# Routing tail with its power ahead of the scatters and a second PSUM bank, and a final stage unrolled with projections and biases first

### Which function is being tuned?

```python
h = h + hybrid_mixer(rms_norm(h, g_attn[i]), ...)          # ends with mixed @ w_out
h = h + moe(rms_norm(h, g_moe[i]), ...)
gate = jax.nn.sigmoid(rms_norm(h, g_ple[i]) @ w_ple_gate[i])
h = h + gate * (p[i] @ w_ple_proj[i])
return rms_norm(h, g_final)
...
# in moe():
logits = xf.astype(jnp.float32) @ w_router.astype(jnp.float32) + b_router.astype(jnp.float32)
top_vals, top_idx = lax.top_k(logits, TOP_K)
gates = jax.nn.softmax(top_vals, axis=-1)
...
return act @ w2[e] + b2[e]
...
out = jnp.zeros((n, d), y.dtype).at[row_tok].add(y * row_w.astype(y.dtype)[:, None])
```

### What does the change do?

In the mixer's tail the squares, the mean and the power of a tile's norm are moved one step earlier, ahead of the scatters of that step in GpSimd's program. From tile 3 on, the second half of the output projection writes to a bank of its own, so that it need not wait for the first half to be read. The turning of a tile comes behind the routing of earlier ones, and the one-hot rows of a tile are written by one instruction instead of four. The row numbers for the finish are worked out at the start of the experts' phase, and the wait for the scatters is moved from the end of the mixer to just before the first fetch of a list.

The finish is unrolled. All tiles' h and projections stay in SBUF; p is turned and projected for all 8 tiles first, while the gate weights arrive as whole rows and are scaled by g_ple and split; six of eight biases are worked out there too, as one product of three stacked parts. The loop over tiles then holds the two halves of the gate products with the next tile's turning between them, in two PSUM banks by turns. The sum of h and the gated projection goes to GpSimd (the last tile's stays on VectorE, in halves), and the stores go to SP's queue.

```diff
+        OWN_BANK = NG - OUT
+        def out_bank(t, n):
+            return score[1][:, 0:HALF] if n and t >= OWN_BANK else proj[:, :]
...
-                if 0 <= n - OUT - 1 < NT:
-                    square_h(n - OUT - 1)
...
+                if 0 <= n - OUT < NT:
+                    square_h(n - OUT)
+                if 0 <= n - OUT - 1 < NT:
                     copy_hT(n - OUT - 1)
...
-                if 0 <= n - OUT - 1 < NT:
-                    t = n - OUT - 1
+                if 0 <= n - OUT < NT:
+                    t = n - OUT
                     pool.wait_ge(s("h_mean"), t + 1)
...
-            pool.wait_ge(s("scattered"), 16 * NT * TOPK)
...
             def project_out(t, n):
-                if n:
+                if n and t >= OWN_BANK:
+                    pe.wait_ge(s("max1"), NG)
+                    pe.wait_ge(s("h1"), 2 * t)
+                elif n:
                     pe.wait_ge(s("h1"), 2 * t + 1)
...
-                        ins = nc.tensor.matmul(proj[:, :], a[t % 2][:, k, :], w[:, k, n * HALF:(n + 1) * HALF],
+                        ins = nc.tensor.matmul(out_bank(t, n), a[t % 2][:, k, :], w[:, k, n * HALF:(n + 1) * HALF],
...
-                pe.wait_ge(s("h1"), min(2 * t + 6, 2 * NT))
+                pe.wait_ge(s("h1"), min(2 * t + (6 if t + 2 < OWN_BANK else 5), 2 * NT - 1))
...
-                if 0 <= n - OUT - 1 < NT:
-                    turn_h(n - OUT - 1)
...
                     count(n - OUT - 3)
+                if 0 <= n - OUT - 1 < NT:
+                    turn_h(n - OUT - 1)
...
-                if 0 <= n - OUT - 1 < NT:
-                    mean_h(n - OUT - 1)
...
+                if 0 <= n - OUT < NT:
+                    mean_h(n - OUT)
+                if 0 <= n - OUT - 3 < NT:
                     put(n - OUT - 3)
+                if 0 <= n - OUT - 3 < NT - 2:
                     share(n - OUT - 3)
-            put(NT - 1)
...
+            share(NT - 2)
             share(NT - 1)
...
-            own.step(nc.vector.tensor_tensor(big, onehot[:, :, :, :].rearrange("p t k e -> p (t k) e"),
-                                             pass_start[:, :].unsqueeze(1).broadcast_to([P, NT * TOPK, E_]), ALU.mult))
-            settle(dve, s)
-            own.step(nc.vector.tensor_reduce(first[:, :, :].rearrange("p t k -> p (t k)"), big, AX.X, ALU.add))
-            own.step(nc.vector.scalar_tensor_tensor(first[:, :, :], first[:, :, :], float(BR), place[:, :, :], ALU.mult, ALU.add))
-            own.step(nc.vector.tensor_copy(g["y_row"][:, :], first[:, :, :].rearrange("p t k -> p (t k)")))
...
+            own.step(nc.vector.tensor_tensor(wide[:, :, :], onehot[:, :, :, :].rearrange("p t k e -> p (t k) e"),
+                                             pass_start[:, :].unsqueeze(1).broadcast_to([P, NT * TOPK, E_]), ALU.mult))
+            settle(dve, s)
+            own.step(nc.vector.tensor_reduce(first[:, :, :].rearrange("p t k -> p (t k)"), wide[:, :, :], AX.X, ALU.add))
+            own.step(nc.vector.scalar_tensor_tensor(first[:, :, :], first[:, :, :], float(BR), place[:, :, :], ALU.mult, ALU.add))
+            own.step(nc.vector.tensor_copy(g["y_row"][:, :], first[:, :, :].rearrange("p t k -> p (t k)")))
...
+            start = first_row(pool, 0)
+            pool.wait_ge(sem("m_scattered"), 16 * NT * TOPK)
+            fetch_numbers(start)
...
+        part = [sb(f"part{t}", [P, D]) for t in range(NT)]
+        h = [sb(f"h{t}", [P, D]) for t in range(NT)]
+        y_rows = [sb(f"y_rows{j}", [P, TOPK, D]) for j in range(2)]
...
+        bank = [ps(f"bank{j}", [P, D]) for j in range(2)]
...
+        raw = [raw_own, part[7], part[6], part[5], part[4]]
...
+            def load_gate(k):
+                if k >= RAW:
+                    sp.wait_ge(s("gate_lo"), k - RAW + 1)
+                sp.dma_start(raw[k % RAW][:, :], dram["w_ple_gate"][0, k * P:(k + 1) * P, :]).then_inc(s(f"w{k % RAW}"), 16)
...
+            for a in range(3):
+                sp.dma_start(b2_raw[a * E_:(a + 1) * E_, :], dram["b_e2"][0]).then_inc(s("b2"), 16)
+            for a in range(2):
+                sp.dma_start(h[4 + a][:, :].rearrange("p (a c) -> p a c", c=PLE),
+                             dram["p"][0, 0, a * 4 * P:(a + 1) * 4 * P, :].rearrange("(a p) c -> p a c", p=P)).then_inc(s("p"), 16)
+            for k in range(KP):
+                sp.dma_start(w_proj[k][:, :], dram["w_ple_proj"][0, k * P:(k + 1) * P, :]).then_inc(s("w_proj"), 16)
+            load_gate(0)
+            load_h(0)
+            load_gate(1)
+            load_gate(2)
+            load_h(1)
+            load_gate(3)
+            load_gate(4)
+            load_h(2)
+            load_gate(5)
...
+            def add(t):
+                pool.wait_ge(s("mult"), t + 1)
+                pool.wait_ge(s("hn"), t + 1)
+                nc.gpsimd.tensor_tensor(h[t][:, :], h[t][:, :], part[t][:, :], ALU.add).then_inc(s("h3"), 1)
+            gather(0, range(TOPK))
+            gather(1, range(TOPK))
             root(0, 0)
+            gather(2, range(TOPK))
+            root(1, 0)
             for t in range(NT):
+                if t + 3 < NT:
+                    gather(t + 3, (0, 1))
+                if t:
+                    add(t - 1)
+                if t + 3 < NT:
+                    gather(t + 3, (2, 3))
                 if t:
                     root(t - 1, 1)
...
+            def project(t):
+                pe.wait_ge(s("pT"), 2)
+                if t >= 2:
+                    pe.wait_ge(s("part"), t - 1)
                 for n in range(2):
                     for k in range(KP):
+                        ins = nc.tensor.matmul(bank[t % 2][:, n * HALF:(n + 1) * HALF], pT[t][:, k, :],
+                                               w_proj[k][:, n * HALF:(n + 1) * HALF], start=k == 0, stop=k == KP - 1)
+                ins.then_inc(s("proj"), 1)
+            def bias(t):
+                pe.wait_ge(s("added"), t)
                 for n in range(2):
+                    ins = nc.tensor.matmul(bias_ps[:, n * HALF:(n + 1) * HALF], denseT[:, t, :],
+                                           b2_parts[:, n * HALF:(n + 1) * HALF], start=True, stop=True)
+                ins.then_inc(s("bias"), 1)
...
+            def gate(t, n):
+                if n == 0:
+                    pe.wait_ge(s("hT_lo"), t + 1)
+                    if t < 2:
+                        pe.wait_ge(s("part"), 7 + t)
+                    else:
+                        pe.wait_ge(s("sig"), t - 1)
+                for k in range(KD):
+                    for m, (a, w) in enumerate(((hT_hi, gate_hi), (hT_hi, gate_lo), (hT_lo, gate_hi))):
+                        ins = nc.tensor.matmul(bank[t % 2][:, n * HALF:(n + 1) * HALF], a[t % 2][:, k, :],
+                                               w[:, k, n * HALF:(n + 1) * HALF], start=k == 0 and m == 0,
+                                               stop=k == KD - 1 and m == 2)
                 ins.then_inc(s("gate"), 1)
...
+            pe.wait_ge(s("w_proj"), 32)
+            for t in range(NT):
+                project(t)
+                if t == 0:
+                    pe.wait_ge(s("denseT"), 1)
+                    pe.wait_ge(s("b2_lo"), 1)
+                if t < 6:
+                    bias(t)
+                if t == 6:
+                    turn(0)
+            pe.wait_ge(s("gate_lo"), KD)
+            for t in range(NT):
+                gate(t, 0)
+                if t + 1 < NT:
+                    turn(t + 1)
+                if t in (1, 2):
+                    bias(5 + t)
+                gate(t, 1)
...
+            def high_gate(k):
+                act.wait_ge(s(f"w{k % RAW}"), 16 * (k // RAW) + 16)
+                nc.scalar.activation(gate_hi[:, k, :], raw[k % RAW][:, :], ACT.Copy, scale=g_ple[:, k:k + 1]).then_inc(s("gate_hi"), 1)
+            def evict(t):
+                act.wait_ge(s("proj"), t + 1)
+                if t in split_for:
+                    act.wait_ge(s("gate_lo"), split_for[t])
+                nc.scalar.activation(part[t][:, :], bank[t % 2][:, :], ACT.Copy).then_inc(s("part"), 1)
...
+            for t in range(NT):
+                if t:
+                    sigmoid(t - 1)
+                if t + 1 < NT:
+                    high_h(t + 1)
+                if t:
+                    squares_out(t - 1)
+                if t + 2 < NT:
+                    squares_in(t + 2)
...
+            def low_gate(k):
+                dve.wait_ge(s("gate_hi"), k + 1)
+                nc.vector.scalar_tensor_tensor(gate_lo[:, k, :], raw[k % RAW][:, :], g_ple[:, k:k + 1],
+                                               gate_hi[:, k, :].bitcast(F32), ALU.mult, ALU.subtract).then_inc(s("gate_lo"), 1)
...
+            def mult(t):
+                dve.wait_ge(s("sig"), t + 1)
+                dve.wait_ge(s("part"), t + 1)
+                nc.vector.tensor_tensor(part[t][:, :], part[t][:, :], sig[:, :], ALU.mult).then_inc(s("mult"), 1)
...
+            for t in range(NT):
```

(235 more changed lines are left out.)

239 lines of the change are left out of this document (49 added, 190 removed).

### Where does the old version spend its time?

How to read it: one execution, slowest core, us unless ns; L and a number is a source line. 1 busy time by engine, 2 the same in 40 slices (tenths; PEclk the granted TensorE clock), 3 DMA queues, 4 the chain that set the end, 5 groups by cost and what they waited for, 6 DMA issues and landing times. The chain is left out here.

```text
span 2744.3 us, 39163 instructions
## 1 busy us (share of the span) xinstructions
PE 2494.5 (91%) x12218; PEld 1996.1 (73%) x12219; DVE 1705.5 (62%) x2646; ACT 1368.1 (50%) x1846; POOL 270.3 (10%) x360
## 2 busy tenths in 40 slices
PE   6899999989863999999999999999999999995597
PEld 5566777767652777878877878798879988973365
DVE  6566543344335887766778767766766667663565
ACT  3344454453112666655656665655655556552222
POOL 1111011010122000000000000000000000001131
PEclk9999999989875999999999999999999999997698
DMA  3064414435325899876869696966876669674641
GB/s 119 8 197 145 148 54 139 146 97 190 112 49 188 321 357 352 298 271 218 320 251 362 231 340 219 345 217 223 308 262 219 224 224 320 210 247 160 200 159 63
DMA packets 336791, 584.05 MB, mean 213 GB/s; under 512 B 17576, under 2 KB 114344, under 8 KB 336656
## 3 DMA queue, kind: packets, MB, share of 16 engines
q1 hardware_dynamic: 310000, 497.88, 52.2%
q0 software_dynamic: 16192, 47.11, 5.3%
q10 hardware_dynamic: 10528, 38.15, 3.8%
HBM read 496.53 MB, written 86.56 MB: 212 GB/s over the span
## 5 line engine op out<-in xcount | busy, mean ns | idle before, releaser
L1553 DVE TENSOR_TENSOR e_lo<-e_raw,e_hi 128x2048 fp32r<-128x2048 f32 x346 | 790.7, 2287 | 183.7 <-ACT e_hi L1383 183.4
L1383 ACT ACTIVATE e_hi<-e_raw 128x2048 fp32r<-128x2048 f32 x346 | 659.5, 1912 | 184.5 <-PE e_prod L1321 90.9
L1281 PE MATMUL e_prod<-e_xT,e_hi 128*128 128x448 f32 x1456 | 486.5, 385 | 1.7 <-ACT e_y L1410 1.7
L1283 PE MATMUL e_prod<-e_xT,e_lo 128*128 128x224 f32 x1664 | 410.5, 267 | 0.0
L1259 PE MATMUL e_prod<-e_hi,e_xT 128*128 128x512 f32 x1216 | 399.3, 400 | 0.0
L1283 PEld LDWEIGHTS e_prod<-e_xT,e_lo 128*128 128x128 f32 x1664 | 326.2, 196 | 6.1 <-issue 2.1
L1281 PEld LDWEIGHTS e_prod<-e_xT,e_hi 128*128 128x128 f32 x1456 | 283.3, 195 | 22.1 <-ACT e_y L1410 5.0
L1259 PEld LDWEIGHTS e_prod<-e_hi,e_xT 128*128 128x128 f32 x1216 | 232.2, 191 | 55.5 <-issue 2.2
L1259 PE MATMUL e_prod<-e_lo,e_xT 128*128 128x512 f32 x608 | 243.1, 400 | 1.7 <-issue 1.7
L1321 PE MATMUL e_prod<-e_hi,e_act_hi 128*128 128x512 f32 x568 | 229.5, 404 | 0.0
L1321 PE MATMUL e_prod<-e_hi,e_act_lo 128*128 128x512 f32 x568 | 224.1, 395 | 0.0
(11 more groups left out here) (313 smaller groups left out, 3847.2 us busy)
## 6 DMA issues: line engine op xcount, KB each, us to landing
e_raw<-in_w_e_dram SPq DMA_DIRECT2D x384, 1024.0 KB, 9.9
scratch_y<-m_zeros SPq DMA_DIRECT2D x23, 2048.0 KB, 10.6
scratch_y<-e_y ACTq DMA_DIRECT2D x32, 512.0 KB, 8.3
m_w_raw<-in_w_in_dram SPq DMA_DIRECT2D x24, 512.0 KB, 4.4
scratch_y<-e_y ACTq DMA_DIRECT2D x13, 384.0 KB, 9.5
m_prob<-in_x_dram SPq DMA_DIRECT2D x8, 512.0 KB, 4.0
m_w_raw<-in_w_out_dram SPq DMA_DIRECT2D x8, 512.0 KB, 4.2
m_kT<-in_x_dram SPq DMA_DIRECT2D x8, 512.0 KB, 4.1
```

Of the source, the lines that this page charges most:

```text
L1281: nc.tensor.matmul(out[:, :, 0:BR], w_hi[:, k, cols], xT[:, kk, :, :], start=kk == 0, stop=False)
L1283: ins = nc.tensor.matmul(out[:, 1, 0:BR], w_lo[:, k, cols], xT[:, kk, 0, :], start=False, stop=False)
L1383: nc.scalar.activation(hi[c % (AHEAD + 1)][:, :, :], raw[c % RAW][:, :, :], ACT.Copy).then_inc(s("hi"), 1)
L1553: nc.vector.tensor_tensor(lo[slot][:, :, :], raw[c % RAW][:, :, :], hi[slot][:, :, :].bitcast(F32), ALU.subtract).then_inc(s("lo"), 1)
```

### How long did it take before?

| what | value |
|---|---|
| time, median of 3 runs | 2738.93 us (2737.03 to 2739.26) |
| profiled execution, its own time | 2746.03 us |
| its span | 2744.3 us |
| PE busy over the span | 2494.5 us (91%) |
| DVE / ACT / POOL busy | 1705.5 / 1368.1 / 270.3 us |
| 720 to 840 us: PE busy in each 20 us | 14.92, 17.23, 16.05, 14.52, 9.58, 3.67 us |
| the same: granted clock | 0.84, 0.88, 0.74, 0.82, 0.50, 0.50 |
| 2527.6 to 2579.4 us: PE busy, granted clock | 16.7 of 51.8 us, 0.50 to 0.53 |
| 2579.4 to 2724.0 us: PE busy, granted clock | 134.54 of 144.6 us, 0.92 |
| scatters of token numbers, issue to landing | 3.6 to 13.9 us, median 7.8 |

### Did it help?

Faster: a run takes 3.3% less time than it did.

The changed kernel takes 2647.97 us (median of 4 runs, 2642.98 to 2651.17) against 2739.1 us: a ratio of 0.9665, 95% interval 0.9648 to 0.9683, so about 91 us less. The two profiled executions differ by 99.4 us of span (2744.3 and 2644.9 us). The first load of the finish moves from 2527.7 to 2484.0 us, so 43.7 us of that lie ahead of the finish, and the finish itself goes from 216.6 to 160.9 us, 55.7 us less.

The account below looks back on a forecast made before the run. The prediction took TensorE to set the final stage's pace and the norm's wait on GpSimd to hold the routing tail: 2739 - 45 (finish) - 38 (tail) = 2656 us, range 2632 to 2696.

Parts of the forecast that it names:

- 45 us saved in the finish: Final stage: 68 us off the loop, less 13 us for a longer stretch ahead and 10 us left for gathers.
- 38 us in the mixer's tail: Routing tail: 25 us from four tiles, some 10 us at the last norm, plus row numbers and part of the fetch gap.
- the step at about 12 us: Final loop: without projections, biases and evictions a tile costs 10.92 us of gate products and 0.9 us of turning, not 20.5.
- The stretch ahead of the loop: Finish before the first gate product: projections moved there make it end near 65 us instead of 52, giving back 13 us.
- Eight steps of 20.5 us: Old final loop: eight tiles counted as some 164 us, against 96 us after the change, a gain of 68 us.
- The allowance of 10 us for gathers: Final loop: 10 us left for gathers, 2 MB per tile in 12 us instead of 20, that may hold VectorE.
- The tail's mechanism: Routing tail: normalization waits on GpSimd's power behind four scatters; some four tiles gain 8 us less remaining waits: 25 us.
- the last norm some 10 us sooner: Routing tail: the last tile's norm comes some 10 us sooner, counted besides the 25 us of some four tiles.
- row numbers and part of the 14 us ahead of the first fetch: Before the first fetch: row numbers (3 us) and part of 14 us leave the path, though scatters must still land first.

### Why was the prediction right, and where its steps missed?

The prediction said 2656 us, range 2632 to 2696, as the sum of 45 us saved in the finish and 38 us in the mixer's tail. Measured are 2648 us; in the profiles 55.7 us come from the finish and 43.7 us from ahead of it. With the new finish put alone into the old kernel it took 2682.9 us instead of 2736.4, and its finish 162.2 us, so the split holds apart from the traces, too. That the forecast came within 8 us is in part luck, since errors of both signs met in it.

**Main cause in the finish: a tile's step went from 20.5 to 12.5 us, since the projection and its chain of waits left the loop and went where TensorE had been idle.** The prediction named that mechanism and put the step at about 12 us. The gates of all tiles took 155.4 us before and take 100.1 us now. In the chain that ended last, a step of the old loop was 10.9 us of gate products, 5.0 of projection and 4.7 of turning, sigmoid, product and the waits between; in a step of the new loop TensorE is busy for 12.01 of 12.55 us. The finish's single edits were not tried one by one, so the shares of the two banks and of the sum on GpSimd stay open.

- *The stretch ahead of the loop was mis-sized.* The prediction let it grow from 52 to 65 us for the projections. It is 52.3 us. Cutting the projection products by half left it at 52.4 us, so weights, gathers, splits and the first tile's norm fill that time on their own, and the projections lie in their shade. They fit with nothing to spare: whole, they keep TensorE busy for 33.30 of the last 33.40 us. The 5.1 us for one projection was also not its price in the new place. In the old loop TensorE stood idle ahead of each projection, for sigmoid, product and the turning of p, and came to it at half the clock. One stretch of an old projection, and the whole stretch of projections after the change (length; busy us of PE, weight loads, DVE, ACT and POOL with their instructions; granted clock; DMA share, GB/s):

```profile
2718.10:2720.50 2.40, 2.35 (x3) 1.18 (x4) 1.38 (x2) 0.99 (x2) 0.00 (x0) 0.50 0.00 0
```

```profile
2503.40:2536.80 33.40, 33.30 (x85) 15.81 (x86) 26.71 (x24) 17.63 (x18) 5.14 (x5) 0.95 0.66 252
```

  The first, of the kernel before, ran at 0.50, which is 1.2 GHz; the second, of the changed one, back to back at 0.95 of 2.4 GHz, and there one projection of 8 instructions is busy for 3.6 us. The Trainium skill, TensorE: Matmul & The Clock Gate, Part 1, puts a matmul of the same columns at twice the spacing at the idle clock; the trace agrees with it, with instructions 0.86 us apart at 0.50 and 0.43 us apart at full clock.
- *The old loop was counted too long.* Eight steps of 20.5 us are 164, but the first tile's projection lay ahead of its first gate product, within the 52 us; the gates took 155.4. That is 8.6 us too much gain in one term, and the stretch ahead gave 11.8 us more than was put down, so the two partly cancel.
- *The allowance of 10 us for gathers was more than double what came.* Eight tiles took 4.1 us over the 96 us that were put down for them, whatever took it.

**Main cause in the tail: the norm's wait for GpSimd and the single bank together kept TensorE idle, and the change breaks both.** The norm needs a power of -1/2 from GpSimd, which stood behind scatters. With the power put back there the changed kernel lost 13 us, with one bank for both halves of the output projection 6 us, with both undone 33 us of the tail's 45. In the old order VectorE sat 4.4 us ahead of a norm, waiting for the power; the addition that frees the bank stood behind that norm, so TensorE could not begin the second half (before tile 7's it stood for 4.0 us, until 786.76 us) and came back to it at half the clock, with products 0.43 us apart instead of 0.23. That addition and TensorE's first product behind it, in the kernel before:

```profile
786.03 0.68 DVE L946 TENSOR_TENSOR m_negc<-m_proj,m_kT 128x512 f32<-128x512 f32 x1
786.76 0.80 PE L706 MATMUL m_proj<-m_x_hi,m_w_hi 128*128 128x512 f32 x1 [3.96 <-DVE m_negc L946]
```

Attention's last rows stood behind the late norm in the same way: from 680 to 800 us TensorE waited 9.5 us for additions and 9.5 us for these rows, 0.6 us for the rows after the change. With the power sooner the addition is not late; with a second bank TensorE has other work. Either alone keeps more than half of the gain, so neither run alone shows what both are worth. The last 8 to 12 us of the 45 come from what stayed in the kernel with both undone: 5.6 us of them stand behind the last norm, which the counts follow by 13.5 us there, as in the changed kernel, and not by 19.1. Squares and mean one step sooner, the new order of turning and routing and the one-hot rows in one instruction stayed; their single parts were not tried.

- *The tail's mechanism was named by half.* The prediction gave the power's place 8 us for each of four steps, cut to 25 us in all, and did not mention the bank, without which the tail's trace keeps 35 of the 45 us. From tile 3's norm to tile 7's 101.1 us became 67.5, so 33.6 us. It put the last norm some 10 us sooner on top; the total at the last norm is 39.4 us, and the counts gain 5.6 us more, which more than made up for the next step.
- *The step that failed: row numbers and part of the 14 us ahead of the first fetch were to leave the path.* Nothing left it. From the counts to the experts' first product with a weight 51.3 us became 53.0. The row numbers now cost VectorE 3.0 us at the start of the experts (810.99 to 813.96 us), ahead of what the first product needs; and moving the wait for the scatters out of the mixer did not let the next phase begin sooner. With the last tile's four scatters left out the first load of the experts came 7.0 us behind the last write of the table of passes instead of 10.3 to 16.0, and still 12.7 us behind the last scatter; as far as this one run shows, the scatters hold the change of phase with or without that wait.

### What carries over to other kernels?

Price an instruction at the clock that it will have in its new place: work that stands behind an idle gap of TensorE can look dearer than it is (5.1 us here for 3.6), and a stretch that waits for loads can take it in for nothing while there is room. Where a wait has two guards, an early producer and a second buffer, undo them together as well as one by one: 13 and 6 us apart were 33 us together, and in the traces 16 and 10 were 37. A wait taken out of the program pays only if nothing behind it stands for the same thing.

### What did the runs show of the hardware that was not expected?

Moving work to GpSimd left it little room in the new loop. One step of the changed kernel (start and end, length; busy us of PE, weight loads, DVE, ACT and POOL with their instructions; granted clock; DMA share, GB/s), and GpSimd's timeline in one step:

```profile
2592.95:2605.50 12.55, 12.01 (x57) 9.76 (x56) 10.42 (x11) 4.25 (x6) 10.10 (x7) 1.00 0.66 212
```

```profile
2567.76 1.46 POOL L1807 DMA_INDIRECT z_y_rows<-scratch_y,y_row  x1 [0.18 <-issue]
2569.53 2.00 POOL L1807 DMA_INDIRECT z_y_rows<-scratch_y,y_row  x1 [0.30 <-issue]
2571.54 2.75 POOL L1820 TENSOR_TENSOR z_h<-z_h,z_part 128x1024 f32<-128x1024 f32 x1
2574.43 1.87 POOL L1807 DMA_INDIRECT z_y_rows<-scratch_y,y_row  x1
2576.61 1.02 POOL L1807 DMA_INDIRECT z_y_rows<-scratch_y,y_row  x1 [0.30 <-issue]
```

TensorE is busy for 12.01 of 12.55 us, VectorE for 10.42 and GpSimd for 10.10. Issuing an indirect DMA took GpSimd 0.94 us at the start of the finish, where VectorE was nearly idle, and up to 2.00 us in the loop. The sum of h and the projection, 128x1024, took it 2.71 us on average, where VectorE needs 1.21 us for an addition of the same shape. The Trainium skill, GPSIMD Engine Reference, opening paragraphs, calls VectorE roughly twice as fast in such work; the trace agrees, with 2.2 times.

Loads became slower in the faster tail: from 690 to 800 us a tile's x took a median of 9.8 us from issue to landing, against 3.5 us in the kernel before. In the profiled execution of the changed kernel VectorE waited 7.5 us for it at one tile; in two others with the same code there, without the last scatters and with half of the projections, 2.1 and 4.9 us at most. What slows these loads was not looked into.
